# Two expert sums in PSUM used in turn, and four banks for the mixers in place of six

### What does this kernel compute?

```python
def hybrid_layer(x, ...):
    z = rms_norm(x, norm1_g) @ w_in
    ...                                   # pooling, windowed attention, short convolution, differential attention
    x = x + y @ w_out
    x = x + peer_ffn(rms_norm(x, norm2_g), w_query, sub_keys, peer_u, peer_v)
    return x

def peer_ffn(xn, w_query, sub_keys, peer_u, peer_v):
    ...                                   # idx, gate: top 16 experts of each head and token
    h = einsum('thkd,td->thk', peer_u[ib], xb)
    a = gb * gelu(h)
    return einsum('thk,thkd->td', a, peer_v[ib])
```

### What does the change do?

There are two expert sums of two banks each, and a tile uses the one of its parity. VectorE adds a tile's sum to x in the third chunk of the next tile, after that chunk's dot products. TensorE waits, at the start of a tile, for the addition of two tiles ago. The mixers keep four banks. Because block m+1's mixer may need the x of the last tile added, the slices of all engines begin three chunks later in every block but the first, and are dealt over 59 chunks instead of 62.

```diff
-BANKS = 6
+BANKS = 4
+SUMS = 2
+ADD_AT = 2
...
-        ysum = ctx.enter_context(nc.psum_tensor("ysum", [P, DM], f32))
+        ysum = [ctx.enter_context(nc.psum_tensor(f"ysum{i}", [P, DM], f32)) for i in range(SUMS)]
...
+            lead = ADD_AT + 1 if m else 0
             for c in range(CHUNKS):
                 if not slices_first:
                     next(peer)
-                while ran < len(slices) and spent * (CHUNKS - 2) < (c + 1) * total:
+                while ran < len(slices) and spent * (CHUNKS - 2 - lead) < (c + 1 - lead) * total:
...
-                if k == 0 and n:
-                    pe.wait_ge(s_x, n // (HEADS * TOPK))
+                tg = n // (HEADS * TOPK)
+                if k == 0 and tg >= SUMS:
+                    pe.wait_ge(s_x, tg - SUMS + 1)
...
-                        mm = nc.tensor.matmul(ysum[outs, q * 512:(q + 1) * 512], diag[toks, n % NDIAG, :],
+                        mm = nc.tensor.matmul(ysum[tg % SUMS][outs, q * 512:(q + 1) * 512], diag[toks, n % NDIAG, :],
...
-                        e = V.tensor_tensor(part, ysum[outs, q * 512:(q + 1) * 512], part, ALU.add)
+                        e = V.tensor_tensor(part, ysum[tg % SUMS][outs, q * 512:(q + 1) * 512], part, ALU.add)
...
-                if c % per_tile == 0 and cg:
+                if c % per_tile == ADD_AT and cg >= per_tile:
                     add_tile(cg // per_tile - 1)
```

### What does the profiler show before the change?

The page is one execution under the profiler, slowest core; times in us unless marked ns, Lnnn a source line. Parts: engine busy times, 40 slices in busy tenths (PEclk is TensorE's granted clock), DMA queues, the critical chain, the costliest instruction groups (busy, mean ns, idle before and its releaser), DMA issues.

```text
span 3041.1 us, 37523 instructions
## 1 busy us (share of the span) xinstructions
PE 2109.0 (69%) x12704; PEld 1048.0 (34%) x12704; DVE 2148.6 (71%) x5267; ACT 1129.8 (37%) x3444; POOL 1191.1 (39%) x1028
## 2 busy tenths in 40 slices
PE   7868688667886877566676777667677556565556
PEld 6654354224442433133343343224344111111111
DVE  4645678887667778777656878887766777776665
ACT  3412345653233444533223445552323322222222
POOL 0014333343443344343444444343444444444443
PEclk9889899778987898788888889878998767767777
DMA  4159999989999999999999999989999999999998
GB/s 158 61 219 418 375 410 414 385 342 414 404 419 406 416 419 419 370 351 419 413 410 420 415 396 420 401 355 392 420 420 421 418 420 419 419 417 419 409 421 357
DMA packets 173840, 1170.89 MB, mean 385 GB/s; under 512 B 19280, under 2 KB 19408, under 8 KB 42576
## 3 DMA queue, kind: packets, MB, share of 16 engines
q0 software_dynamic: 147456, 1073.81, 86.2%
q1 hardware_dynamic: 26192, 94.68, 8.1%
HBM read 1166.32 MB, written 2.10 MB: 384 GB/s over the span
## 4 chain that ended last, share of the span: by engine, by line
DMA 37%; DVE 23%; PE 23%; ACT 8%; issue 6%; POOL 3%; DVEq 0%; SPq 0%; POOLq 0%; ACTq 0%
DMA gather<-experts,idx 37%; PE ysum L548 13%; DVE gather L1039 12%; PE bank L406 5%; POOL gather L364 3%; DVE sd L816 3%; PE bank L507 2%; ACT diag L755 2%; ACT amp L747 2%; ACT L597 1%; ACT gel L740 1%; DVE x L1016 1%; ACT sd L597 1%; DVE shared L843 0%; PE bank L453 0%
## 5 line engine op out<-in xcount | busy, mean ns | idle before, releaser
L364 POOL DMA_INDIRECT gather<-experts,idx x1024 | 1190.9, 1163 | 1830.1 <-PE ysum L548 1492.2
L548 PE MATMUL ysum<-gather,diag 64*64 64x512 f32 x8192 | 1277.6, 777 | 797.3 <-ACT diag L755 751.2
L1039 DVE CUSTOM_DVE_ANT_0 gather<-gather,xc 128x1024 f32<-128x1024 f32 x1024 | 1224.3, 1224 | 585.8 <-DMA gather<-experts,idx 583.5
L548 PEld LDWEIGHTS ysum<-gather,diag 64*64 64x64 f32 x8192 | 369.6, 174 | 1606.4 <-ACT diag L755 966.9
L740 ACT ACTIVATE gel<-hdot 128x4 f32<-128x4 f32 x255 | 52.4, 205 | 1662.9 <-DVE hdot L1039 1662.9
L406 PE MATMUL bank<-xnT,w 128*128 128x256 f32 x1984 | 468.9, 392 | 11.8 <-DVE xnT L805 11.8
L406 PEld LDWEIGHTS bank<-xnT,w 128*128 128x128 f32 x1984 | 378.3, 195 | 108.8 <-issue 45.3
L755 ACT ACTIVATE diag<-cc,amp 128x64 f32<-128x64 f32 x1020 | 268.5, 333 | 2.2 <-PE ysum L548 2.2
L747 ACT ACTIVATE amp<-gel,gate 128x1 f32<-128x1 f32 x1020 | 216.8, 283 | 8.3
L816 DVE RECIPROCAL sd<-sd 128x256 f32<-128x256 f32 x60 | 105.1, 1751 | 119.5 <-ACT sd L597 119.3
L740 ACT ACT_TABLE_LOAD x124 | 159.1, 1283 | 2.2
(11 more groups left out here) (116 smaller groups left out, 1497.6 us busy)
## 6 DMA issues: line engine op xcount, KB each, us to landing
w<-weights SPq DMA_DIRECT2D x168, 512.0 KB, 8.0
gather<-experts,idx POOLq DMA_INDIRECT x1024, 11.8
y_out<-x SPq DMA_DIRECT2D x4, 512.0 KB, 7.7
x<-x_in SPq DMA_DIRECT2D x2, 512.0 KB, 5.4
g2b<-g_rows SPq DMA_DIRECT2D x2, 512.0 KB, 11.2
x<-x_in SPq DMA_DIRECT2D x1, 1024.0 KB, 12.1
cc<-consts_in SPq DMA_DIRECT2D x1, 635.5 KB, 6.6
late<-late_in SPq DMA_DIRECT2D x2, 256.0 KB, 9.0
```

The lines of the kernel that those rows point to most:

```text
L364: pool.indirect_dma_start(gather[:, n % SLOTS, :], None, uv_d[m // 2], bass.IndirectOffsetOnAxis(ap=idx[:, g % 2, k:k + 1], axis=0)).then_ ...
L548: mm = nc.tensor.matmul(ysum[outs, q * 512:(q + 1) * 512], diag[toks, n % NDIAG, :], gather[toks, n % SLOTS, DM + hf * 512:DM + (hf + 1) * ...
L1039: e = V.tensor_tensor_reduce(out=gather[:, n % SLOTS, 0:DM], in0=gather[:, n % SLOTS, 0:DM], in1=xc[:, :], scale=1.0, scalar=0.0, op0=ALU. ...
```

### How long did it take before?

| what | value |
|---|---|
| time, median of 3 runs | 3038.73 us (3035.6 to 3039.03) |
| the profiled execution, time and span | 3042.86 us, 3041.1 us |
| busy: TensorE, VectorE, ScalarE, GpSimd | 69%, 71%, 37%, 39% |
| gathers: number, MB, share of the 16 DMA engines | 1024, 1073.81, 86.2% |
| all DMA traffic | 1170.89 MB, mean 385 GB/s |
| GB/s in 20 us before the first switch of tiles, 560 to 580 us | 384 |
| GB/s in 580 to 600, 600 to 620, 620 to 640 us | 375, 299, 312 |
| GB/s in 1260 to 1280, 1320 to 1340 us (attention's last slices) | 328, 332 |
| GB/s in 920 to 940, 2400 to 2420, 2700 to 2720 us (near other switches) | 389, 412, 414 |
| GB/s in 1080 to 1100, 1100 to 1120 us | 420, 420 |

### What did the forecast say?

The prediction took the expert gathers to bound the kernel. From 3039 us it took 5 us of gain, added 25 for late slices and 4 for the mixers' dealing and the first mixer: 3063 us, range 3030 to 3095.

### What happened to the run time?

New time over old: 1.0054, so slower.

The changed kernel takes 3055.62 us (median of 5 runs, 3053.39 to 3057.09) against 3038.73 us: a ratio of 1.0054, with a 95% interval of 1.0039 to 1.0069. It is slower by about 17 us, 7 us less than forecast.

The account below looks back on a forecast made before the run.

Parts of the forecast that it names:

- The expert gathers bound the kernel: Whole kernel: gathers carry 1,074 of 1,171 MB near 420 GB/s; 1,024 gathers of about 2.5 us take some 2,560 us.
- The mechanism, z or y behind the copy of t: Attention slices: the fifth bank is the first again, so z or y waits for ScalarE's copy; experts 7 or 4 us late.
- The slice that the prediction took as its example for z: Slice with z at 1100.16 us: z would start near 1109.7, its experts near 1113.4 instead of 1106.51, 7 us late.
- 2 us for each of 18 slices in all blocks: Loss of 2 us for 8 slices with z and 10 with y or pooling, less where traffic sags, 25 us in all.
- Five gathers, 12.5 us, in flight behind a late chunk: Gather queue: nine slots, four waiting for TensorE, leave five gathers or 12.5 us in flight, hiding most of one delay.
- 5 us of gain from the wait that goes: Tile ends: TensorE's seven waits for additions, 44.2 us, vanish; at most 9 us over seven tiles, counted as 5 gained.
- 4 us for dealing each mixer out over three chunks fewer: Mixer dealing: three chunks fewer for each mixer, and the mixer in front of the first gather, add about 4 us.
- the sum, 3063 us: Whole kernel: 3039 - 5 + 25 + 4 = 3063 us, in a range of 3030 to 3095.
- the banks' term: Attention slices: expert matmuls made late by four banks were to cost 25 us in all.
- two terms that were added up: Blocks and mixers: 25 us for late slices with four banks, and about 4 us for denser dealing and the first mixer.
- The stated other end: Gathers: the five in flight hide every late expert matmul, only 5 us of gain stay, near 3033 us; faster had 0.18.
- the prediction's 3.7 us for z: TensorE in attention slices: z was taken to last 3.7 us, starting near 1109.7 with the experts near 1113.4.

### Why was the prediction right, and where its terms were off?

The main cause of the loss is the mixers' four banks. Put into the kernel before with nothing else, they take it from 3038.05 to 3055.93 us, as much as the whole change (3055.62). Five banks give 3040.93 us. An attention slice has up to five jobs that each take a bank, or six with the pooling. With four banks the fifth (z, a projection, or y, a sum of squares) waits on TensorE for ScalarE's copy of the first (t, a transpose); that copy stands behind the chunk's diagonals, and so the chunk's expert matmuls, which free the gather slots, come late.

- The expert gathers bound the kernel: right. In 260 us of block 1 the traffic fell from 415 to 390 GB/s, 15.5 us' worth, and block 1 is the only block that grew: by 13.6 us, where the two profiled executions differ by 12.7.
- The mechanism, z or y behind the copy of t, and the expert matmuls 7 us late behind z: right. In the changed kernel TensorE waited 4.76 us for the copy in front of a z that then took 5.26 us, and the expert matmuls came 8.75 us after the first diagonal began. With four banks alone those behind a late z in block 1 came 9.8 to 11.3 us after the last dot product, and 1.4 to 1.8 before: 8 to 10 us late. The slice that the prediction took as its example for z, though, has only four jobs, as it has one set of scores, and with four banks alone its expert matmuls still came 1.4 us after the last dot product; the late z are those of the slices with two sets.
- 2 us for each of 18 slices in all blocks, less where traffic sags, 25 us in all: this is the term that was mis-sized. Four banks alone cost 17.9 us, not 25. The kernel's lists of jobs have 21 such slices, not 18. In the traces, which differ by 15.7 us, 13.7 fell in block 1, during which the mixer of a first half of the tokens (half 0) is dealt out: seven slices, 2 us each in the mean, but 12.0 of it came over the four that carry a late z and what follows them at once. The fourteen slices of the two mixers of second halves (half 1) cost 0.3 and 1.8 us in their blocks. In a half 0 an exponential stands between the diagonals and the copy, and the expert matmuls came 10 to 11 us after the last dot product; in a half 1 they came after 8 to 9, and the traffic dipped there too (386 against 402 GB/s from 500 to 580 us), but the block hardly grew. Why is open.
- Five gathers, 12.5 us, in flight behind a late chunk: too many. In the two late chunks that were followed, the traffic held near 420 GB/s for 7.5 and 9 us after the last issue, and was down to 33 and 41 GB/s some 2 us later.
- The price isn't fixed for a slice. With the half-0 slices dealt so that a chunk without a slice lay between them, four banks cost 24.4 us (3066.0 against 3041.63 with six), 16.8 of them over the four slices with a late z, 4.2 us each; almost in a row, in the old dealing, the four and what followed at once cost 12.0 us together. The guess that lateness costs only in a row fell with that.
- 5 us of gain from the wait that goes: not there. Two sums with the addition left in place took 3056.45 us, one sum 3055.93. TensorE's wait of 44.2 us vanished, its matmuls started 1.3 us sooner, and the next dot products came no sooner. VectorE set the pace there: from the additions to the next dot products it was idle for 0.04 us at most, at each of the seven switches, before the change too.
- 4 us for dealing each mixer out over three chunks fewer, and for the mixer in front of the first gather: about right, but not to be added up. The later dealing alone cost 6 us (3043.99 us). The first gather left at 193.0 to 197.1 us in four traces with four banks and at 187.6 to 193.6 in three with six, a mean of 4.4 us later with a scatter nearly as large. In the changed kernel the costs overlap: with the late dealing block 1 took 729.5 us on six banks and 735.0 as changed, so the banks cost less there than in the old dealing, and 17.9 and 6 give 16.9 rather than 24. How these split within the changed kernel wasn't separated further.
- That the sum, 3063 us, came within 8 us of 3055.62 is in part luck: the banks' term was 7 us too high and two terms that were added up overlap, while the 5 us taken off for the wait were not there.
- The stated other end, that the gathers in flight hide every late matmul, failed for the half 0. For the half-1 mixers the blocks grew by 0.3 and 1.8 us only, though transfers were lost there as well.

The Trainium skill, page "Perfetto Trace Analysis", section "Optimization Strategy", says that gaps which repeat on the engine that should be saturated can mean too little SBUF or PSUM for the next tile. The trace agrees in part: the repeated gap was PSUM's (12 waits of z for the copy, 33.5 us in the changed kernel, eight of them while gathers ran), but it showed on TensorE, which wasn't the saturated one, and reached the transfers through it.

### What carries over to other kernels?

When a ring of buffers is shared by several jobs of one in-order slice, count the jobs of the longest slice: one buffer fewer than that makes the slice wait for an engine's work of its own turn, and everything behind it on that queue is late; here five banks cost 3 us and four 18. A wait in the profile is worth what reaches the binding resource: 44 us of waiting on TensorE were worth nothing that the runs could tell, because VectorE had no idle time behind them, while lateness beyond what the transfers in flight cover was paid in lost transfers.

### What was not expected of the hardware?

TensorE's clock fell near the end of its wait for the copy, and so z itself grew. In the changed kernel TensorE had been idle 4.76 us at a granted clock of 0.97 when z began; in the first 2.5 us of z the clock was 0.50 (1.2 of 2.4 GHz), 0.87 in the next 2.7 us, and z took 5.26 us. In the run with four banks and spaced slices z took 6.71 us after a wait of 4.93 us, with 0.50 and 0.57. Before the change, with the clock at 1.00, z took 3.72 us:

```profile
1100.10:1103.90 3.80, 3.78 (x18) 2.97 (x16) 2.79 (x7) 0.00 (x0) 0.96 (x2) 1.00 1.02 423
```

In the run with four banks alone z took 6.41 us after a wait of 3.30 us, with 0.50 and 0.62. Short waits went either way: after 1.71 us z took 3.69 us in the changed kernel, after 2.15 us it took 5.38 us with four banks alone. So waits of 3 to 5 us on TensorE made the work behind them 1.5 to 3 us longer, which the prediction's 3.7 us for z left out. The Trainium skill, page "TensorE: Matmul & The Clock Gate", section "Part 1: The HAM clock gate (the "warmup" mystery)", says that the throttled state is the default and that activity releases it; the trace agrees, with 0.50 after the wait and 1.00 by the time the expert matmuls ran.
